# Hybrid short-conv / gated-DeltaNet layer: last projection round reordered to K, Q, V, A, Z, with Z's matmuls placed between the first chunk steps

## What was changed

The last of the four rounds is written out separately on every engine. Its tiles run in the order AX, K, Q, V, AC, AB, Z. k k^T of heads 0, 1, 2 and 3 is computed inside the tiles AX, K, Q and V, each from the same pair of PSUM banks, and stored one head at a time. The lane inverse stands on VectorE behind V's convolution, ahead of the A group's elementwise work. Z's 16 units go to banks 6 and 7 and are issued in pieces between the matmuls of the first two chunk steps (`opening`). The masks are built during the round and not behind it, several chunk tiles and masks change their place in SBUF, and waits that stood at the head of the chunk steps are dropped or moved to the instruction that needs them. Towards the end of the chunk steps ScalarE's fourth split of the output weights moves by two instructions, and the first output tile waits for three of them first and the fourth later. The pieces below stand in the order SyncE, GpSimd, ScalarE (last_round, opening), VectorE (last_round, opening), TensorE (last_units to last_round, opening).

```diff
-        KK_BANK = [4, 6, 4, 6]
+        KK_BANK = 6
+        LAST = [AX, K, Q, V, AC, AB, Z]
+        LAST_BANK = [0, 2, 0, 2, 0, 2, 6]
...
+            def last_loads():
...
+                load_last(5)
+                load_ada(4, j)
+                load_ada(5, j)
+                load_last(6)
+                store_kk(2)
+                load_ada(6, j)
+                load_ada(7, j)
+                store_kk(3)
+                sp.wait_ge(s.tile_mm, nth(3, j))
+                load_gates(0)
+                sp.wait_ge(s.kk_early, 16 * NH)
+                sp.wait_ge(s.diag_moved, M_GATES)
+                load_kk(0)
+                load_kk(1)
+                load_gates(1)
...
+            def last_round():
+                j = NH - 1
+                proj_lo(1, j)
+                proj_lo(2, j)
+                ada_block(0, j)
+                ada_block(1, j)
+                proj_lo(3, j)
+                ada_block(2, j)
+                ada_block(3, j)
+                proj_lo(4, j)
+                ada_block(4, j)
+                ada_block(5, j)
+                proj_lo(5, j)
+                lane_triangle()
+                ada_block(6, j)
+                ada_block(7, j)
+                chunk_masks()
+                proj_lo(6, j)
...
+            def last_round():
...
+                inverse_norm(stats, 1.0, None)
+                act.wait_ge(s.lane_step, L_MASKED)
+                act.activation(lower_lanes[:, :, :, :], lower_lanes[:, :, :, :], ACT.Exp).then_inc(s.lane_step, 1)
+                act.wait_ge(s.gate_step, 14)
+                act.activation(chunk_decay[:, :, :], chunk_decay[:, :, :], ACT.Exp).then_inc(s.gate_act, 1)
+                act.activation(key_decay[:, :, :], key_decay[:, :, :], ACT.Exp).then_inc(s.gate_act, 1)
+                wait(s.conv_step, conv + 6)
+                act.activation(flat(q_t, j), flat(q_t, j), ACT.Silu).then_inc(s.silu_done, 1)
+                wait(s.silu_done, silus + 2)
+                wait(s.k_norm, NH)
+                squares_of(q_t, j, 2)
+                copy_kk(3)
+                wait(s.tile_mm, nth(3, j))
+                tap(flat(v_t, j), bank(LAST_BANK[3], 2), col_b, C_QKV + 3 * 3 * NH + 2 * NH + j, s.conv_tapped)
+                inverse_norm(stats + 1, 1.0, qscale_col)
+                take_keys(0)
+                decays(0)
+                falls(0)
+                wait(s.conv_step, conv + 9)
+                act.activation(flat(v_t, j), flat(v_t, j), ACT.Silu).then_inc(s.silu_done, 1)
+                proj_hi(6, j, nth(4, j))
+                wait(s.cx_ready, NH)
+                tap(flat(a_t, j), cx[:, :], col_a, C_CA + 2 * AT + j, s.conv_tapped)
...
+            def opening():
+                j, stats = NH - 1, 3 * NH - 1
+                act.wait_ge(s.ya_raw, NH)
+                act.wait_ge(s.diag_moved, M_INV_OUT)
+                act.activation(sq_hi_end[:, :], flat(a_t, j), ACT.Square).then_inc(s.sq_hi_done, 1)
+                spread(0, 0)
+                norm_log(stats, 1.0 / GROUP, sq_end)
+                take_inverse(0, 0)
+                wait(s.stat_ln, stats + 1)
+                act.activation(sq_end[:, :], sq_end[:, :], ACT.Exp, scale=-0.5).then_inc(s.stat_rs, 1)
+                take_keys(1)
+                decays(1)
+                falls(1)
+                spread(1, 1)
+                wait(s.tile_mm, NH * NPOS)
+                take_last_level(0, 0)
+                for half in range(2):
+                    act.activation(flat(z_t, j)[:, half * BANK:(half + 1) * BANK], bank(LAST_BANK[6] + half),
+                                   ACT.Silu).then_inc(s.z_taken[half], 1)
+                take_inverse(1, 1)
+                wait(s.silu_done, 3 * NH)
+                dn_vc(0)
...
+            def last_round():
...
+                lane_beta()
+                last_conv4(flat(v_t, j), bank(LAST_BANK[3], 2), 2, 2)
+                dve.wait_ge(s.stat_rs, 3 * j + 2)
+                dve.tensor_tensor(flat(q_t, j), flat(q_t, j), sq[:, :], ALU.mult).then_inc(s.q_norm, 1)
+                lane_identity()
+                lane_inverse()
+                dve.wait_ge(s.ada_mm, j + 1)
+                dve.tensor_tensor(mod[:, ds(GT1 + j * 8, 8)], bank(6)[:, 0:8],
+                                  col_a[:, ds(C_ADAB + GT1 + j * 8, 8)], ALU.add).then_inc(s.mod_taken, 1)
+                dve.wait_ge(s.mod_taken, NH)
+                dve.scalar_tensor_tensor(out=scale2[:, :], in0=mod[:, SC2:SC2 + KT], scalar=1.0,
+                                         in1=col_a[:, C_N2:C_N2 + KT], op0=ALU.add,
+                                         op1=ALU.mult).then_inc(s.mod_step, 1)
+                dve.wait_ge(s.tile_mm, nth(4, j))
+                dve.tensor_tensor(cx[:, :], bank(LAST_BANK[4], 2), flat(a_t, j), ALU.mult).then_inc(s.cx_ready, 1)
+                chunk_mask(0)
+                dve.wait_ge(s.conv_tapped, 4 * NH)
+                conv_tap(flat(a_t, j), cx[:, :], col_a[:, C_CA + AT + j:C_CA + AT + j + 1], 1, s.conv_step)
+                dve.wait_ge(s.conv_step, 11 * j + 10)
+                conv_tap(flat(a_t, j), cx[:, :], col_a[:, C_CA + j:C_CA + j + 1], 2, s.conv_step)
+                dve.wait_ge(s.conv_step, 11 * j + 11)
+                dve.wait_ge(s.tile_mm, nth(5, j))
+                dve.tensor_tensor(flat(a_t, j), bank(LAST_BANK[5], 2), flat(a_t, j), ALU.mult).then_inc(s.ya_raw, 1)
+                dve.wait_ge(s.ya_raw, NH)
+                last_squares(a_t, 2, sq_end, sq_lo_end, sq_hi_end)
...
+            def opening():
+                dve.wait_ge(s.masks_ready, 1)
+                dve.wait_ge(s.gate_act, 6)
+                dve.memset(st[:, :, :], 0.0).then_inc(s.dn_st, NH)
+                chunk_product(0, 0)
+                chunk_lower(0, 0)
+                dve.wait_ge(s.w_lo_done, NH * NPOS)
+                chunk_scores(0, 0)
+                chunk_keys(0, 0)
+                level_b(0, 0, 0, "P")
+                level_b(0, 0, 0, "T")
+                chunk_mask(1)
+                level_b(0, 0, 1, "P")
+                dve.wait_ge(s.stat_rs, 3 * NH)
+                dve.scalar_tensor_tensor(out=flat(a_t, NH - 1), in0=flat(a_t, NH - 1), scalar=col_a[:, C_NA + NH - 1:C_NA + NH],
+                                         in1=sq_end[:, :], op0=ALU.mult, op1=ALU.mult).then_inc(s.ya_norm, 1)
+                chunk_product(1, 1)
+                chunk_lower(1, 1)
+                level_b(0, 0, 1, "T")
+                level_b(0, 0, 2, "P")
+                chunk_scores(1, 1)
+                dve.wait_ge(s.tile_mm, NH * NPOS)
+                level_b(0, 0, 2, "T")
+                chunk_keys(1, 1)
...
+            def last_units(i, first, count):
+                slot = W_SLOT[i]
+                for u in range(first, first + count):
+                    half, k = u // KT, u % KT
+                    mm = three_pass(bank(LAST_BANK[i] + half),
+                                    [(w_split[:, slot, 0, k, :], w_split[:, slot, 1, k, :],
+                                      h_half(0, k, half), h_half(1, k, half))], first=k == 0, last=k == KT - 1)
+                if first + count == UNITS:
+                    mm.then_inc(s.tile_mm, 1)
+            def last_tile(i, free, count, cut=None, hd=None):
+                pe.wait_ge(s.w_lo_done, nth(i, NH - 1))
+                pe.wait_ge(free, count)
+                if cut is None:
+                    last_units(i, 0, UNITS)
+                else:
+                    last_units(i, 0, cut)
+                    kk_blocks(hd)
+                    last_units(i, cut, UNITS - cut)
+            def last_round():
+                j = NH - 1
+                conv = 11 * j
+                gate_rows_turned()
+                pe.wait_ge(s.z_taken[0], j)
+                last_tile(0, s.z_taken[1], j, 8, 0)
+                last_tile(1, s.conv_step, conv, 8, 1)
+                last_tile(2, s.ax_taken, NH, 8, 2)
+                statistic(3 * j, ones_r)
+                last_tile(3, s.conv_step, conv + 3, 12, 3)
+                statistic(3 * j + 1, ones_r)
+                last_tile(4, s.conv_step, conv + 6)
+                pe.wait_ge(s.kk_copied, NH)
+                ada_columns(j)
+                last_tile(5, s.conv_step, conv + 9)
...
+            def opening():
+                pe.wait_ge(s.w_lo_done, NH * NPOS)
+                pe.wait_ge(s.mod_taken, NH)
+                last_units(6, 0, 5)
+                pe.wait_ge(s.cx_ready, NH)
+                key_products(0)
+                last_units(6, 5, 2)
+                pe.wait_ge(s.ya_raw, NH)
+                pe.wait_ge(s.q_norm, NH)
+                scores(0)
+                keys_turned()
+                last_units(6, 7, 2)
+                statistic(3 * NH - 1, group_ones_r, sq_hi_end, sq_lo_end)
+                last_units(6, 9, 1)
+                inverse_turned(0, 0)
+                last_units(6, 10, 2)
+                pe.wait_ge(s.stat_ln, 3 * NH)
+                level_b(0, 0, 0, "P")
```

(241 more changed lines are left out.)

199 lines of the change are left out of this document (90 added, 109 removed).

## The program it belongs to

```python
p = h @ w_in[i]
a_b, a_c, a_x, qkv, z, beta_logit, alpha = jnp.split(p, cut, axis=-1)
ya = a_b * causal_dwconv(a_c * a_x, conv_a_w[i])
ya = rmsnorm(ya.reshape(b, l, A_GROUPS, A_GROUP_DIM), ...).reshape(b, l, A_WIDTH)
qkv = jax.nn.silu(causal_dwconv(qkv, conv_qkv_w[i]))
q, k, v = jnp.split(qkv.reshape(b, l, 3 * DN_HEADS, DN_HEAD_DIM), 3, axis=2)
o = gated_delta_rule(l2norm(q), l2norm(k), v.astype(jnp.float32), g, beta)
o = rmsnorm(o, norm_dn_w[i]) * jax.nn.silu(z.reshape(b, l, DN_HEADS, DN_HEAD_DIM))
y = jnp.concatenate([ya, yb], axis=-1) @ w_out[i]
```

## The kernel as it stood

| | before |
|---|---|
| time, median of 3 runs | 1360.33 us (1358.64 to 1361.65) |
| the profiled execution's own time | 1360.24 us |
| its span | 1358.5 us |
| PE busy | 1275.3 us (94%) |
| POOL / DVE / ACT busy | 728.9 / 716.3 / 574.8 us |
| mean granted TensorE clock | 0.97 |

### Profiler output for the unedited kernel

The page is one execution under the profiler, slowest core; times in us unless marked ns, Lnnn a source line. Parts: engine busy times, 40 slices in busy tenths (PEclk is TensorE's granted clock), DMA queues, the critical chain, the costliest instruction groups (busy, mean ns, idle before and its releaser), DMA issues.

```text
span 1358.5 us, 16947 instructions
## 1 busy us (share of the span) xinstructions
PE 1275.3 (94%) x6138; PEld 1060.2 (78%) x6138; DVE 716.3 (53%) x860; ACT 574.8 (42%) x836; POOL 728.9 (54%) x484
## 2 busy tenths in 40 slices
PE   3799999999995999899779999999999999999997
PEld 2568888888884999778658888888888878888886
DVE  2834425253355555364756565556555556458545
ACT  3234616445264444534654444444444453315221
POOL 4445777667572333511676565555656575435440
PEclk8699999999996999999889999999999999999999
DMA  8242433415323401101113322333233248434501
GB/s 326 66 109 78 120 81 93 124 56 137 89 80 51 162 17 69 62 1 31 32 32 93 93 63 77 94 93 88 59 87 93 86 142 322 152 120 160 206 22 62
DMA packets 155500, 133.49 MB, mean 98 GB/s; under 512 B 16480, under 2 KB 131757, under 8 KB 155437
## 3 DMA queue, kind: packets, MB, share of 16 engines
q1 hardware_dynamic: 155436, 132.65, 32.4%
HBM read 114.50 MB, written 18.13 MB: 98 GB/s over the span
## 4 chain that ended last, share of the span: by engine, by line
PE 68%; POOL 11%; issue 9%; DVE 5%; DMA 3%; ACT 2%; SPq 0%; POOLq 0%; DVEq 0%; ACTq 0%
PE ps L2137 19%; PE ps L2138 19%; PE ps L2139 19%; PE ps L2304 4%; POOL ada_raw L907 3%; POOL ada_raw L910 2%; POOL w_split L882 2%; DMA ada_first<-in_ada_w_dram 1%; PE ps L2323 1%; POOL ada_raw L912 1%; PE ps L2320 1%; DVE ada_first L1613 1%; POOL h_p L1023 1%; DMA x_hi<-in_x_dram 1%; POOL ada_sum L916 1%
## 5 line engine op out<-in xcount | busy, mean ns | idle before, releaser
L2137 PE MATMUL ps<-h_p,w_units 128*128 128x512 f32 x616 | 242.0, 393 | 11.7 <-POOL h_p L1023 10.2
L2138 PE MATMUL ps<-h_p,w_units 128*128 128x512 f32 x616 | 241.4, 392 | 0.0
L2139 PE MATMUL ps<-h_p,w_units 128*128 128x512 f32 x616 | 241.2, 392 | 0.0
L2137 PE MATMUL ps<-h,w_split 128*128 128x512 f32 x448 | 175.2, 391 | 0.0
L2139 PE MATMUL ps<-h,w_split 128*128 128x512 f32 x448 | 174.4, 389 | 0.0
L1034 POOL TENSOR_TENSOR w_units<-f_units,w_units 128x512 fp32r<-128x512 f32 x88 | 112.7, 1290 | 114.8 <-ACT w_units L1428 47.9
L2138 PE MATMUL ps<-h,w_split 128*128 128x512 f32 x448 | 174.3, 389 | 0.0
L1059 POOL TENSOR_TENSOR wd_split<-wd_raw,wd_split 128x1024 fp32r<-128x1024 f32 x44 | 110.1, 2509 | 109.7 <-ACT wd_split L1524 109.7
L2137 PEld LDWEIGHTS ps<-h_p,w_units 128*128 128x128 f32 x616 | 116.7, 190 | 37.5 <-issue 8.4
L2088 DVE TENSOR_TENSOR ad_split<-ad_raw,ad_split 128x512 fp32r<-128x512 f32 x40 | 98.9, 2486 | 77.8 <-ACT ad_split L1525 77.8
L2137 PE MATMUL ps<-wd_split,ad_split 128*128 128x512 f32 x352 | 137.2, 390 | 2.2 <-DVE ps L2046 1.9
(11 more groups left out here) (309 smaller groups left out, 2390.0 us busy)
## 6 DMA issues: line engine op xcount, KB each, us to landing
w_up_raw<-in_w_up_dram SPq DMA_DIRECT2D x44, 512.0 KB, 5.3
wd_raw<-in_w_down_dram SPq DMA_DIRECT2D x44, 512.0 KB, 4.2
ada_raw<-in_ada_w_dram SPq DMA_DIRECT2D x32, 512.0 KB, 4.2
w_raw<-in_w_in_dram SPq DMA_DIRECT2D x28, 512.0 KB, 5.3
act_dram<-cg SPq DMA_DIRECT2D x22, 512.0 KB, 3.3
ad_raw<-act_dram SPq DMA_DIRECT2D x44, 256.0 KB, 4.5
ada_first<-in_ada_w_dram SPq DMA_DIRECT2D x4, 2048.0 KB, 17.4
h_room<-in_w_out_dram SPq DMA_DIRECT2D x8, 512.0 KB, 7.8
```

The costliest lines, as they stand in the source:

```text
L2137: pe.matmul(dst, a_hi, b_hi, start=(first and n == 0), stop=False, skip_group_check=onto)
L2138: pe.matmul(dst, a_hi, b_lo, start=False, stop=False, skip_group_check=onto)
L2139: mm = pe.matmul(dst, a_lo, b_hi, start=False, stop=(last and n == len(pairs) - 1), skip_group_check=onto)
```

## Expected

A chain of small dependent steps was taken as the only bound where the change acts. At most 23 us of gain, less 3 to 4 us of gaps and 3 us of lateness, left about 16.5 us: 1344 us, range 1338 to 1352.

## Measured

Change in run time: -1.5%.

The kernel after takes 1340.18 us (median, 1338.65 to 1340.70) beside 1360.99 us before (median of four runs) on the same chip: 20.8 us less, ratio 0.9847, 95% interval 0.9835 to 0.9859. In a later comparison it took 1339.81 us, ratio 0.9839 (0.9819 to 0.9859).

What follows compares the result with a forecast made beforehand.

Steps and rivals of the forecast that it cites:

- What there was to gain, between Z's last part and the third chunk step: From 399.5 to 450.5 us: 17.4 us of TensorE idle time plus 5.6 us from slow matmuls, 23 us at most.
- The chain is not shortened, only moved: Lane inverse, from lanes' start to first inverses spread: its 15.7 us stay, but move under TensorE work needed anyway.
- What was set against it: First two chunk steps: 3 to 4 us of hand-over gaps, plus 3 us for a late lane inverse or A tail.
- The wait for the normalised q, 12.23 us, as the largest: TensorE's largest single wait between 399.5 and 450.5 us, 12.23 us for normalised q, behind the lane inverse on VectorE.
- The way to a slower kernel: Lanes start so late that Z waits and A group work stands open, clock down: about 1365 us; slower given 0.04.

## Looking back

### Why the prediction was right

The main cause of the 20.8 us: before the change, the inverses of the 16x16 diagonal blocks (a chain of 30 small VectorE operations, with a way out to DRAM and back) began only when the last projection tile, Z, had ended, and TensorE soon had nothing else to do; after it, the same chain ("the lanes") runs 28.9 us earlier, under projection tiles that TensorE must compute anyway. Two runs show it from both sides. With 8.2 us of that chain left out of the kernel before, the time fell by 8.3 us. With the chain's end, and all VectorE work behind it, put back by 21.9 us in the kernel after, TensorE waited 18.29 us and the time was 1360.98 us, as before the change (ratio 1.0005, 0.9995 to 1.0015). The second run does not tell the inverses from the work that follows them on VectorE: TensorE's wait there was for the first operation behind the lanes, which reads a PSUM bank that Z writes.

**What there was to gain, between Z's last part and the third chunk step: 17.4 us of idle time on TensorE and 5.6 us for matmuls run at 1.2 GHz, 23 us at most.** Right. The idle time in that stretch is now 1.1 us, the granted clock there is 1.00, and PE's busy time over the kernel is 5.6 us shorter with the same number of matmuls (4.2 us in a second traced execution, so the exact agreement is luck). The third chunk step begins 21.5 us earlier.

**The chain is not shortened, only moved.** Right: from the lanes' start to the end of ScalarE's first copy of the inverses it even takes 22.2 us after the change, 15.7 us before, and TensorE does not wait for it. There is room: when the lanes' end was put back by 21.9 us, TensorE waited 18.29 us, so 3.6 us of the delay were absorbed.

**What was set against it: 3 to 4 us of new gaps at the hand-overs to other engines in the first two chunk steps, and 3 us for lanes, or elementwise work of the A group, that come late on VectorE.** This is the term that was mis-sized, about 6.5 us where the runs show some 2.3 us, and it is why 1344 us was forecast for 1340.18 us. Z's pieces fill almost every hand-over: of the 1.1 us of idle time 0.35 and 0.71 us are left there. TensorE waited neither for the lanes nor for the A group. What was not foreseen is a small return of 1.2 us behind the third chunk step's start, where TensorE waits 1.08 and 0.71 us for ScalarE's copies; of 21.5 us it leaves 20.3 us.

**The wait for the normalised q, 12.23 us, as the largest.** The number was right, the name only a label. With the product that normalises q moved ahead of the lanes, and nothing else, the kernel before took 2.4 us longer (ratio 1.0023, 1.0009 to 1.0037): 12.62 us of waiting moved to the first inverse. The prediction did not suffer from the label, since it counted the idle time of the whole stretch and not this wait.

**How the gain divides.** With the lanes early but Z issued in one piece, the kernel took 1343.39 us and, in a second comparison, 1345.80 us: 17.2 and 15.1 us of the gain without the interleaving. Z's pieces add 3 to 6 us, of which 2.6 us are bare waits, in the traced execution whose clock held; in the other traced one the clock fell as well, which delayed the third chunk step by another 2.6 us in the opening and by 1.1 us ahead of it. How often it falls in executions without a trace stays open. What the pieces would gain without the early lanes is not shown: with VectorE late they gained nothing, but there Z itself was held. The waits dropped at the steps' heads were not tried by themselves, since Z's result shares its place in SBUF with the lanes' inverses and the A group's squares; nor were the other parts of the reordering, such as the earlier k k^T and the masks built during the round, tried one by one.

**The way to a slower kernel, 1365 us if the lanes came so late that Z's start waited for them.** Its mechanism is real: with the lanes started 24.1 us later, TensorE waited 18.29 us at Z's start, and behind the wait matmuls took 0.63 us for 0.40 us. The third chunk step began 20.1 us later, and the time was 1360.98 us, the time of before and not more.

### What to carry to other kernels

When TensorE idles behind a long chain of small dependent operations, do not shorten the chain first: find the earliest point at which its inputs can exist, and order independent TensorE work behind that point; measure the lead by delaying the chain on purpose, which also shows the slack. Read from that run's trace which operation is waited for: a delay puts back all that follows on the same engine, and here the slack found, 3.6 us, was that of a small operation behind the chain. Keep one block of independent matmuls in pieces, to be put between hand-overs to other engines: here they filled waits of 0.7 to 1.3 us, and in the two traced executions of the kernel after the clock held there. Of a wait, read what the next instructions need as well: it may be just the first of several that stand behind the same chain.

### What the runs showed of the hardware

The clock was not the same in two executions of one kernel. With Z in one piece, the same waits of 1.30 and 0.78 us stood ahead of the same matmuls, and the granted clock fell to 1.2 GHz in one execution (1.76, 1.91, 2.02, 1.91 us) and stayed at 2.4 GHz in the other (1.10, 1.06, 1.11, 1.16 us), 7.60 against 4.43 us in all. The execution in which it fell there had it fall once before, from about 325.6 to 328.6 us: matmuls that take 0.40 us took 0.63 us, and the granted clock from 326 to 330 us was 0.63, where it was 1.00 in the other execution. TensorE was busy for all 4.00 us in both.

A VectorE operation that takes 0.29 us took 2.49 us in the kernel after. VectorE and GpSimd there:

```profile
391.44 2.49 DVE L1871 TENSOR_TENSOR inv_lanes<-inv_lanes,sub_tmp 128x126 f32<-128x126 f32 x1
```

```profile
391.39 2.39 POOL L903 TENSOR_TENSOR w_split<-w_raw,w_split 128x1024 fp32r<-128x1024 f32 x1 [3.59 <-ACT w_split L1155]
```

It started 0.05 us after GpSimd's low-part split of Z's weights and ended 0.15 us after it. In the run with the lanes late, where GpSimd was idle at that moment, the same operation took 0.29 us and the lanes as a whole 9.3 us and not 11.5 us. The Trainium skill, "SBUF — State Buffer", section "Who interferes with whom", says that a VectorE instruction with two SBUF inputs contends with a GpSimd instruction that reads SBUF, and that the order of issue decides which of the two blocks; this trace agrees. Here the 2.2 us cost nothing: TensorE was not waiting for the lanes, and 3.6 us more were absorbed when their end was put back.
